# One running place in the item list, a sixth width of 184 columns, and shorter index products

### Which function is being tuned?

```python
def moe_ffn(hn, w_router, b_router, w_gate_up, b_gate_up, w_down, b_down):
    logits = (xt @ w_router) + b_router
    top_vals, top_idx = lax.top_k(logits, TOP_K)      # 1024 tokens, 4 of 32 experts each
    gates = jax.nn.softmax(top_vals, axis=-1)
    ...
    h = lax.ragged_dot(xs, w_gate_up, group_sizes) + b_gate_up[e_sorted]   # 1024 -> 2048
    glu = jnp.minimum(h[:, ::2], SWIGLU_LIMIT)
    lin = jnp.clip(h[:, 1::2], -SWIGLU_LIMIT, SWIGLU_LIMIT)
    act = glu * jax.nn.sigmoid(SWIGLU_ALPHA * glu) * (lin + 1.0)
    y = lax.ragged_dot(act, w_down, group_sizes) + b_down[e_sorted]        # 1024 -> 1024
    y = y * gates.reshape(-1)[order][:, None]
    out = jax.ops.segment_sum(y, tok, num_segments=T)
```

### What was edited?

There is a sixth width, 184, between 160 and 208, and so a sixth copy of the code, in both places. The place in the list is held in a register, `item_at`, which starts at 1 and is counted up by an item that was computed. Each width's loops still are four times eight, but a step takes the item at the running place if that is of this width, and otherwise does nothing. `e_index` gets the next item's rows, and computes all eight products of the second half only if these are over 128; otherwise one of them (the first, whose result is zero like the sum of all). The engines other than TensorE keep their instructions, but for one more comparison and sum when `bounds` is made.

```diff
-    S.CLASSES = 5
+    S.CLASSES = 6
...
-        WIDTHS = [P, 144, 160, 208, CAP]
+        WIDTHS = [P, 144, 160, 184, 208, CAP]
...
-            def e_index(i, e):
-
-                pe.wait_ge(e_hot, i + 1)
-                for hb in range(2):
-                    m = product(wide[1][:, hb * 3:hb * 3 + 3],
-                                [(hot[:, t, hb * P:(hb + 1) * P],
-                                  mv3[:, t, bass.ds(e, 1), :].rearrange("p o c -> p (o c)")) for t in range(NT)])
-                m.then_inc(e_ix, 1)
+            def e_index(i, e, n=None):
+
+                pe.wait_ge(e_hot, i + 1)
+
+                def tokens(hb, tiles):
+                    return product(wide[1][:, hb * 3:hb * 3 + 3],
+                                   [(hot[:, t, hb * P:(hb + 1) * P],
+                                     mv3[:, t, bass.ds(e, 1), :].rearrange("p o c -> p (o c)")) for t in range(tiles)])
+
+                tokens(0, NT)
+                if_second(n, lambda: tokens(1, NT).then_inc(e_ix, 1), lambda: tokens(1, 1).then_inc(e_ix, 1))
...
-                e_index(i + 1, nxt)
+                e_index(i + 1, nxt, later)
...
+            upto.append(E - 1)
+            at = pe.alloc_register("item_at")
+            pe.reg_mov(at, 1)
             PART = 8
             for c, w in enumerate(reversed(WIDTHS)):
-                def any_of(low, high, body):
-                    with pe.If(low <= (upto[c] if c < S.CLASSES - 1 else E - 1)):
-                        if c == 0:
-                            body()
-                        else:
-                            with pe.If(high > upto[c - 1]):
-                                body()
-
-                with pe.Fori(0, E // PART) as part:
-                    def inner():
-                        with pe.Fori(0, PART) as j:
-                            i = part * PART + j + 1
-                            any_of(i, i, lambda: item(i, w))
-
-                    any_of(part * PART + 1, part * PART + PART, inner)
+
+                def in_width(body):
+                    with pe.If(pe.snap(at) <= upto[c]):
+                        body()
+
+                def next_item():
+                    i = pe.snap(at)
+                    item(i, w)
+                    pe.reg_mov(at, i + 1)
+
+                def part():
+                    with pe.Fori(0, PART):
+                        in_width(next_item)
+
+                with pe.Fori(0, E // PART):
+                    in_width(part)
```

### Where does the old version spend its time?

How to read it: one execution, slowest core, us unless ns; L and a number is a source line. 1 busy time by engine, 2 the same in 40 slices (tenths; PEclk the granted TensorE clock), 3 DMA queues, 4 the chain that set the end, 5 groups by cost and what they waited for, 6 DMA issues and landing times.

```text
span 3035.8 us, 54340 instructions
## 1 busy us (share of the span) xinstructions
PE 2802.7 (92%) x19249; PEld 2397.7 (79%) x19250; DVE 1165.9 (38%) x3082; ACT 622.8 (21%) x1355; POOL 313.5 (10%) x330
## 2 busy tenths in 40 slices
PE   7999989999989999579998979999799999999994
PEld 5444457777457886579998979999799999999994
DVE  1111146666221211633332324434344544544443
ACT  0233333333101111111111111111112121221122
POOL 0000000000100000200110001111011111111112
PEclk9999989999999999689999989999899999999997
DMA  6111131112220000555555666777687888878873
GB/s 259 35 48 48 42 122 36 47 38 88 84 104 8 14 14 14 224 188 206 192 191 180 236 210 220 269 268 270 211 301 277 292 294 293 293 275 290 296 258 127
DMA packets 95173, 520.84 MB, mean 172 GB/s; under 512 B 23744, under 2 KB 45440, under 8 KB 70528
## 3 DMA queue, kind: packets, MB, share of 16 engines
q1 hardware_dynamic: 74336, 486.21, 43.6%
q0 software_dynamic: 20768, 33.65, 5.3%
HBM read 497.59 MB, written 56.79 MB: 183 GB/s over the span
## 4 chain that ended last, share of the span: by engine, by line
PE 86%; issue 5%; DVE 3%; ACT 2%; DVEq 1%; DMA 1%; ACTq 1%; POOLq 1%; POOL 0%; SPq 0%
PE bank L1035 49%; PE wide L1035 24%; PE bank L1028 5%; PE wide L1138 4%; PE bank L1155 3%; PE bank L1319 1%; ACT prob L873 1%; ACT st_q L853 1%; DVE mx L1557 1%; DMA xg<-d_xn,gidx 1%; PE wide L1141 0%; DVEq L1835 0%; DVE biased L1562 0%; ACTq L808 0%; DVE act_t L1841 0%
## 5 line engine op out<-in xcount | busy, mean ns | idle before, releaser
L1035 PE MATMUL bank<-xe_t,slot 128*128 128x128 f32 (+3 forms) x8192 | 1041.1, 289 | 83.0 <-issue 82.9
L1035 PEld LDWEIGHTS bank<-xe_t,slot 128*128 128x128 f32 x8192 | 1029.3, 193 | 89.2 <-issue 89.0
L1035 PE MATMUL wide<-act_t,slot 128*128 128x128 f32 (+3 forms) x4096 | 525.3, 288 | 10.4 <-DVE act_t L1841 9.3
L1035 PEld LDWEIGHTS wide<-act_t,slot 128*128 128x128 f32 x4096 | 513.0, 191 | 15.7 <-DVE act_t L1841 14.2
L1829 DVE TENSOR_SCALAR glu<-bank,b_gu 128x256 f32<-128x256 f32 x256 | 123.9, 484 | 828.4 <-PE bank L1035 823.6
L986 ACT ACTIVATE sig<-glu 128x256 f32<-128x256 f32 x256 | 106.6, 417 | 911.2 <-DVE glu L1829 813.3
L1035 PE MATMUL bank<-w_in,xt 128*128 128x512 f32 (+1 forms) x512 | 216.5, 579 | 3.8 <-DVEq L1486 3.8
L993 ACT ACTIVATE y_t<-wide,b_dn 128x256 f32<-128x256 f32 x256 | 107.3, 470 | 454.1 <-PE wide L1035 454.1
L1035 PEld LDWEIGHTS bank<-w_in,xt 128*128 128x128 f32 x512 | 96.7, 191 | 111.1 <-issue 110.4
L707 POOL DMA_INDIRECT xg<-d_xn,gidx x66 | 68.3, 1035 | 998.7 <-DVEq L1759 961.1
L1841 DVE TENSOR_TENSOR act_t<-lin,sig 128x256 f32<-128x256 f32 x256 | 109.6, 428 | 44.8 <-issue 8.9
(11 more groups left out here) (257 smaller groups left out, 2526.5 us busy)
## 6 DMA issues: line engine op xcount, KB each, us to landing
slot<-in_w_gu SPq DMA_DIRECT2D x128, 2048.0 KB, 8.5
slot<-in_w_dn SPq DMA_DIRECT2D x64, 2048.0 KB, 7.7
w_in<-in_w_in SPq DMA_DIRECT2D x1, 6144.0 KB, 30.7
w_mem_k<-in_w_mem_kv SPq DMA_DIRECT2D x1, 4096.0 KB, 15.9
w_mem_v<-in_w_mem_kv SPq DMA_DIRECT2D x1, 4096.0 KB, 25.6
x_sb<-in_x SPq DMA_DIRECT2D x8, 512.0 KB, 3.5
cneg<-d_cneg SPq DMA_DIRECT2D x8, 512.0 KB, 5.0
w_o<-in_w_o SPq DMA_DIRECT2D x1, 4096.0 KB, 17.6
```

The lines of the kernel that those rows point to most:

```text
L1035: m = pe.matmul(dst, l, r_, start=(k == 0), stop=(k == n - 1))
```

### How fast was the old version?

| what | value |
|---|---|
| median of the runs | 3048.02 us |
| the profiled execution's own time | 3037.76 us |
| its span, first to last instruction | 3035.8 us |
| TensorE busy | 2802.7 us (92%) |
| VectorE, ScalarE, GpSimd busy | 1165.9, 622.8, 313.5 us |
| mean granted TensorE clock | 0.967 |
| bytes moved | 520.84 MB |

### Did it help?

Faster: a run takes 0.87% less time than it did.

| what | before | with the change |
|---|---|---|
| median of four runs each, same chip | 3046.65 us | 3017.50 us (3013.18 to 3021.31) |
| ratio | 1 | 0.9913, 95% interval 0.9891 to 0.9934 |
| the profiled execution, its span | 3037.76, 3035.8 us | 3015.05, 3013.1 us |

By the ratio the change saves 26 us (20 to 33); the medians lie 29 us apart, the spans of the profiled pair 22.7 us. The forecast was 36.4 us and 3011.6 us. So it is faster, and its median lies within the range of 3000 to 3030 us, but the gain is smaller than the sum said, by more than the interval allows.

A forecast was written before the change was run, and what follows sets the result against it. The prediction took TensorE to bound the kernel, by its matmuls and by waits for its queue, mostly at seams between code copies. Its terms summed to -36.4 us, from 3048.0 to 3011.6 us, range 3000 to 3030.

The forecast's parts named there:

- The seams: TensorE's idle time between code copies of different widths: 52.7 us in three seams becomes 26.5 in four, -26.2 us.
- The sixth width: Gate and down matmuls: two items go from 208 to 184 columns, 7.37 us less each, -14.7 us.
- The index products: Seven of 16 products dropped wherever the next item has 128 rows or fewer, 19 times, branch hidden: -3.3 us.
- Restarts: First 64 matmuls after a seam run at the lower clock; one more seam costs +1.7 us.
- Rival 2: At the shorter seams the clock stays up, so four restarts, 6.8 us, are not paid: 3005 us; chance 0.08.
- Item 1: Before item 1: one more word of bounds read and a longer way to the first matmul, +0.7 us.
- rival 1: Code comes late at four new seams and item 1's double one, 5.9 us each: two 3023, four 3035; chance 0.15.
- What each item pays: TensorE's queue between items: +0.15 us for each of 24 items, less 0.8 for parts no longer crossed, +2.8 us.
- The end of the list: After item 31: six unused steps and one part more delay the last transposes, +2.6 us.
- Rivals 3 and 4: 3: steps over run copies cost 5.9 us, 3228 us, chance 0.04; 4: other expert count, 3019 or 3004, chance 0.03.

The follow-up runs named there:

- e2: The changed kernel with five widths and all sixteen index products, so the running place alone; ratio to the kernel before 0.9914.
- e1: The kernel before with the sixth width alone, old loops and index products kept; ratio to the kernel before 0.9999.
- e3: The changed kernel with all sixteen index products always computed; ratio to the kernel before 0.9897.
- e8: e6 with the 24 unused instructions of e7 and each width's loops in three levels, 4 x 4 x 2; ratio to the kernel before 0.9771.
- e4: The changed kernel with the next item's rows and expert read amid the down products of the item before and held in registers; ratio to the kernel before 0.9841.
- e5: The changed kernel with limits (1 to 31) stated for the running place where read from its register; ratio to the kernel before 0.9882.
- e6: e4 with limits stated for the place and the expert's register, and the two reads apart; ratio to the kernel before 0.9815.
- e7: The changed kernel with 24 never-executed instructions and a branch over them ahead of item 0's copies; ratio to the kernel before 0.9892.
- e9: e8 with the five bounds read within item 0's down products, and the 256-row copy skipped by one test; ratio to the kernel before 0.9757.

### Why was the prediction right, and where it was off?

- **The seams** (-26.2 forecast): 7.1, 7.4, 7.2 and 4.8 us were forecast, 6.76, 7.19, 6.75 and 4.83 measured, with no branch above 0.3 us in them. Right: no branch in them is above 0.25 us, and no transfer of instructions falls into them. e2 shows by itself that this is what the change lives from.
- **The sixth width** (-14.7): the same from the rows. What is left of it once its own seam is paid depends on the loops: nothing with the old ones (e1), 4.9 us with the new ones (e2 against e3).
- **The index products** (-3.3): 0.19 us an item, 3.5 us. Right, and the branch is hidden (e3).
- **Restarts** (+1.7): +2.7. The granted clock behind the first three seams is 0.50, as forecast, and behind the fourth 0.61 over its first 1.9 us; the 144 start takes 10.63 us where 9.92 was forecast from the earlier trace rows. Rival 2 fell, in e8 for seams of 3 to 4 us as well.
- **Item 1** (+0.7): this step failed. It measured +5.9 us of idle time. The prediction priced the loads and the way, and took it that code off a branch comes by itself. The runs showed a 5.2 us wait in straight-line code with a transfer of instructions in it, present in the changed kernel and in those of its layout (e4, e5, e6), absent where 24 instructions more or fewer lie ahead (e7, e3). It is rival 1's mechanism. Rival 1 did name item 1, but for its double jump over the copy for 256 columns; the wait stands before that, behind the jump out of item 0's code.
- **What each item pays** (+2.8): +7.0, a mis-sized term. 0.15 us an item was put on this way; 0.32 us was measured. The operation at L1429 takes 0.234 us where the one at L1408 took 0.065 before, the end of an item at L1414 0.095 where L1411 took 0.043, and two checks and a register operation came with them. e5 confirms it: with the limits stated an item is 0.37 us shorter. The end of an item before, against the row of L1414 under e5:

```profile
L1411 PEldq FUSED_REGOPS  x18: 42/43/43, 2133.2 to 2944.5; - x18
```

- **The end of the list** (+2.6): 3.67 us against 1.06, as forecast. Missed was that the clock falls in this wait too: the 16 transposes took 3.93 us, 1.2 more than before.
- **Rivals 3 and 4** fell: apart from the two long branches at item 1 no branch over a copy took more than 0.26 us in the changed kernel, and two experts went to 184. So what the Trainium skill, page "Runtime: NRT & Kernel Launch", section "Instruction fetch mechanics", says, that a taken branch out of the window of two pages waits for a fetch, does not hold for TensorE in these steps; its other figure, room for 2048 instructions, agrees with the trace as far as it goes: a copy that has run, some 950 instructions, is passed again with no transfer.

The failed step and the mis-sized term make 9.6 us of the 13.7 between -36.4 and -22.7; the clock (1.0 at the seams, 1.2 at the end) and 2.7 us outside of what was changed are most of the rest, and the seams gave 0.9 us more than forecast. That the median came as near to 3011.6 us as it did is in part luck: the medians show a larger gain than the ratio and the profiled pair. Rival 1 with one late load would have given 3017.5 us, the measured median; that too is chance, as other terms were off as well.

### What carries over to other kernels?

A table of specialised code copies costs a seam for each copy, so first make the seam cheap (go on at a running place, few levels to step over, values read ahead of time) and then add copies: the same sixth width gave nothing with the old loops and 4.9 us with the new ones. Where one engine's queue paces the others, read from its rows what each register operation takes (0.04 to 0.23 us here), state the limits of every value that is copied out of a register, and put reads under matmuls in pieces no longer than the queue is ahead. When a comparison of two kernels shows a wait in code that neither of them changed, shift the code by a few instructions that are never executed before believing a difference of that size (here 5.5 us).

### What was not expected of the hardware?

- A wait of 5.2 us without a branch, a load or a semaphore, five instructions behind a far jump, with a transfer of instructions in it; it comes and goes with 24 instructions of layout.
- Far jumps into code that has not run cost 3.3 (e9) to 6.9 us (e1), and at some seams twice (5.05 and 6.92 us in e1); where, moves with the layout.
- TensorE's clock was at its lower level after waits of 3 to 4 us, too. The stretches after four seams and the last transposes of the changed kernel, and those after three seams of e8, whose waits are 3.33, 4.05 and 2.76 us (stretch, us, busy time of PE, PEld, DVE, ACT and POOL, then PEclk, DMA share and GB/s):

```profile
1485.93:1488.00 2.07, 2.07 (x7) 2.07 (x8) 0.00 (x0) 0.00 (x0) 0.00 (x0) 0.50 0.13 55
1623.32:1625.00 1.68, 1.68 (x6) 1.68 (x7) 0.00 (x0) 0.00 (x0) 0.00 (x0) 0.50 0.00 0
1802.35:1804.00 1.65, 1.65 (x7) 1.65 (x8) 0.00 (x0) 0.00 (x0) 0.00 (x0) 0.50 0.22 79
2121.14:2123.00 1.86, 1.86 (x10) 1.86 (x11) 0.00 (x0) 0.00 (x0) 0.00 (x0) 0.61 1.06 449
2968.94:2972.80 3.86, 3.84 (x16) 3.07 (x16) 0.00 (x0) 2.06 (x3) 0.00 (x0) 0.50 0.00 0
```

```profile
1476.58:1478.50 1.92, 1.92 (x7) 1.92 (x8) 0.00 (x0) 0.00 (x0) 0.00 (x0) 0.60 0.95 410
1784.89:1787.00 2.11, 2.11 (x9) 2.11 (x10) 0.00 (x0) 0.00 (x0) 0.00 (x0) 0.50 0.96 412
2097.51:2099.00 1.49, 1.49 (x10) 1.49 (x11) 0.00 (x0) 0.00 (x0) 0.00 (x0) 0.72 0.85 352
```

  So 1.2 GHz was granted over all 16 of the last transposes. Means of 0.60, 0.61 and 0.72 lie between the two levels: there the clock rose within the stretch. A wait of 0.8 us between items left the clock up (7.41 us for 64 matmuls).
- Once in e5 and once in e9 the down products waited 3.4 and 3.8 us for VectorE, which had itself waited for GpSimd's queue; elsewhere this wait is 0.6 us. With the slower clock behind it each cost its item some 6 us (52.21 against 46.36, 51.84 against 45.70), and each of the two profiled executions is the longest of its kernel. Why is open.
